# The triangular inverse of the chunked delta rule on GpSimd, with twelve half jobs for the first segment

**Profile.** One profiled execution on the slowest core, in us unless ns is written; L12 is line 12 of the kernel. 1 busy time (PEld: TensorE's weight loads), 2 busy tenths in 40 slices (PEclk: granted clock), 3 DMA queues, 4 the chain that ended last, 5 costly groups with the idle time before them and its releaser, 6 DMA issues.

```text
span 1641.7 us, 27251 instructions
## 1 busy us (share of the span) xinstructions
PE 1532.3 (93%) x11338; PEld 1341.1 (82%) x11338; DVE 985.2 (60%) x1713; ACT 700.3 (43%) x1088; POOL 62.2 (4%) x84
## 2 busy tenths in 40 slices
PE   4998978999989998888999999899999999999997
PEld 3786777999877676666778877689999999999986
DVE  4765998787565647687956454666543434434653
ACT  5655534534546314345313244556531413224455
POOL 0000100000000040010000000000000000000000
PEclk9999989999899989999999999999999999999999
DMA  6254435233123433522331213333333333233322
GB/s 200 85 146 123 112 98 149 77 90 86 40 63 91 83 76 82 135 79 77 92 104 46 81 34 88 109 111 116 104 89 91 90 91 85 86 88 91 95 68 87
DMA packets 282511, 153.41 MB, mean 93 GB/s; under 512 B 37428, under 2 KB 273132, under 8 KB 282381
## 3 DMA queue, kind: packets, MB, share of 16 engines
q1 hardware_dynamic: 282245, 151.15, 32.6%
q10 hardware_dynamic: 144, 0.52, 0.1%
HBM read 135.06 MB, written 17.00 MB: 93 GB/s over the span
## 4 chain that ended last, share of the span: by engine, by line
PE 71%; DVE 13%; ACT 7%; issue 4%; DMA 3%; SPq 1%; POOL 1%; DVEq 0%; ACTq 0%; POOLq 0%
PE ps L1384 59%; PE ps L1528 3%; DVE of L2095 2%; PE ps L1562 2%; PE ps L1556 2%; DVE w_lo L1732 1%; DVE Xp L2010 1%; DMA qt<-qkv_dram 1%; DVE prod L2009 1%; PE ps L1518 1%; DMA Lp<-lt_dram 1%; POOL VnM L977 1%; PE ps L1609 1%; PE ps L1472 1%; ACT w_hi L1003 1%
## 5 line engine op out<-in xcount | busy, mean ns | idle before, releaser
L1003 ACT ACTIVATE w_hi<-w_raw 128x1024 fp32r<-128x1024 f32 (+3 forms) x258 | 231.5, 900 | 225.4 <-DMA w_raw<-in_w_down 112.2
L1732 DVE TENSOR_TENSOR w_lo<-w_raw,w_hi 128x1024 fp32r<-128x1024 f32 (+3 forms) x258 | 266.2, 1032 | 76.8 <-ACT w_hi L1003 75.8
L1384 PE MATMUL ps<-hh_hi,w_hi 128*128 128x256 f32 (+1 forms) x960 | 178.1, 328 | 7.3 <-DVE yb L1784 3.5
L1384 PE MATMUL ps<-hh_lo,w_hi 128*128 128x256 f32 (+1 forms) x960 | 179.8, 327 | 0.0
L1384 PE MATMUL ps<-hh_hi,w_lo 128*128 128x256 f32 (+1 forms) x960 | 176.1, 326 | 0.0
L2095 DVE SCALAR_TENSOR_TENSOR of<-gl,wdw,of 128x512 f32<-128x512 f32 x240 | 174.2, 766 | 1.1
L1384 PEld LDWEIGHTS ps<-hh_hi,w_hi 128*128 128x128 f32 x960 | 145.1, 189 | 25.9 <-issue 8.3
L1384 PE MATMUL ps<-u_hi,w_hi 128*128 128x512 f32 (+2 forms) x768 | 154.1, 336 | 12.8 <-DVE xT L1770 4.6
L1770 DVE TENSOR_TENSOR xT<-xT,ps 128x512 f32<-128x512 f32 (+2 forms) x152 | 83.9, 552 | 131.0 <-PE ps L1384 130.8
L1384 PEld LDWEIGHTS ps<-hh_hi,w_lo 128*128 128x128 f32 x960 | 146.7, 190 | 15.1 <-issue 1.5
L1384 PEld LDWEIGHTS ps<-hh_lo,w_hi 128*128 128x128 f32 x960 | 145.8, 190 | 14.5 <-issue 1.3
(11 more groups left out here) (289 smaller groups left out, 1931.8 us busy)
## 6 DMA issues: line engine op xcount, KB each, us to landing
w_raw<-in_w_up SPq DMA_DIRECT2D x64, 512.0 KB, 4.0
w_raw<-in_w_in SPq DMA_DIRECT2D x48, 512.0 KB, 4.1
w_raw<-in_w_down SPq DMA_DIRECT2D x64, 256.0 KB, 2.6
w_raw<-in_w_down SPq DMA_DIRECT2D x32, 512.0 KB, 4.1
w_raw<-in_w_out SPq DMA_DIRECT2D x16, 512.0 KB, 4.1
w_raw<-in_w_ple_gate SPq DMA_DIRECT2D x16, 512.0 KB, 4.1
qt<-qkv_dram SPq DMA_DIRECT2D x8, 768.0 KB, 6.0
xin<-in_x_prompt SPq DMA_DIRECT2D x8, 512.0 KB, 6.5
```

The costliest lines, as they stand in the source:

```text
L1003: nc.scalar.activation(w_hi[job.slot][:, 0:job.kts, 0:job.m], w_raw[job.slot][:, 0:job.kts, 0:job.m], ACT.Copy).then_inc(w_hid, 1)
L1384: last = nc.tensor.matmul(dst, weights[w][:, k, 0:m], rows[:, lo:hi], start=n == 0, stop=n == size - 1)
L1732: nc.vector.tensor_tensor(w_lo[job.slot][:, 0:job.kts, 0:job.m], w_raw[job.slot][:, 0:job.kts, 0:job.m], w_hi[job.slot][:, 0:job.kts, 0:jo ...
```

**Timings so far.**

- median of 3 runs: 1643.57 us (1642.87 to 1647.38)
- span of the profiled execution: 1641.7 us
- PE busy: 1532.3 us (93%)
- DVE busy: 985.2 us (60%)
- ACT busy: 700.3 us (43%)
- POOL busy: 62.2 us (4%)
- inverse of the first segment, from clearing `Xp` to the issue of its store: 208.3 to 253.5 us
- inverse of the second segment, likewise: 741.4 to 819.8 us

**Task.**

```python
lmat = jnp.where(strict, jnp.einsum('bhncd,bhnmd->bhncm', k_beta, k) * decay, 0.0)
tmat = lax.linalg.triangular_solve(eye + lmat, jnp.broadcast_to(eye, lmat.shape),
                                   left_side=True, lower=True, unit_diagonal=True)
u = jnp.einsum('bhncm,bhnmd->bhncd', tmat, v_beta)
w = jnp.einsum('bhncm,bhnmd->bhncd', tmat, k_beta * jnp.exp(gc)[..., None])
# then a scan over the chunks; in parallel a causal depthwise convolution of width 31;
# then output projection, MLP, embedding gate
```

**Patch.** The stages `inv0` and `inv` go from VectorE's list to GpSimd's, with the same operations and a semaphore of GpSimd's own for the chain. `vector_load` no longer counts them, so `conv` hands the taps to other slots. The columns of the first segment are spread over 12 slots instead of 10, and what follows them starts two slots later; the second segment keeps 24.

```diff
         own = {"tok": 1.6, "sc": 5, "pr": 1.7, "c1": .7, "c2": .6, "gsq": .9, "gno": .9, "got": 1, "cm": 1, "cs": 1, "dc": 5, "op": 1,
-               "sp": .9, "tap": 1, "pe": .6, "inv0": 2.4}
+               "sp": .9, "tap": 1, "pe": .6}
         for stage in side[h]:
             work += own.get(stage[0], 0)
-            if stage[0] == "inv":
-                work += sum(inverse_work(c) for c in range(stage[2], stage[3])) / 350
...
-    h = inverse(0, h, 10)
+    h = inverse(0, h, 12)
...
+            step = Chain(pool, pch).step
+            def inverse_start(s):
+                step(nc.gpsimd.memset(Xp[:, :], 0.0))
+                step(nc.gpsimd.memset(Xp[:, 0:C * C:C + 1], 1.0))
+
+            def inverse_columns(s, first, end):
+                pool.wait_ge(lt_ld, 32 * (s + 1))
+                if first == 0:
+                    step(nc.gpsimd.tensor_tensor(Lm, Lm, bc(rates[:, :], 1, C), ALU.mult))
+                for c in range(first, end):
+                    n = C - 1 - c
+                    pr = prod[:, 0:(c + 1) * n].rearrange("p (m j) -> p m j", j=n)
+                    step(nc.gpsimd.tensor_tensor(pr, bc(Xm[:, 0:c + 1, c], 2, n), bc(Lm[:, c, c + 1:C], 1, c + 1), ALU.mult))
+                    ins = nc.gpsimd.tensor_tensor(Xm[:, 0:c + 1, c + 1:C], Xm[:, 0:c + 1, c + 1:C], pr, ALU.subtract)
+                    if c < C - 2:
+                        step(ins)
+                    else:
+                        ins.then_inc(inv, 1)
...
-            def inverse_start(s):
-                step(nc.vector.memset(Xp[:, :], 0.0))
...
-            def inverse_columns(s, first, end):
-                dve.wait_ge(lt_ld, 32 * (s + 1))
...
```

More of the change, by code:

```diff
@@ L614, in build @@
         b6, b7 = sem("bank6_free"), sem("bank7_free")
-        dch, ach = sem("dve_chain"), sem("act_chain")
+        dch, ach, pch = sem("dve_chain"), sem("act_chain"), sem("pool_chain")
         x_ln, x_xs, x_tr, x_hi, x_lo = (sem(n) for n in ("x_ln", "x_scaled", "x_tr", "x_hi", "x_lo"))
@@ L988, in sample @@
                         mask(2 * (k - 7) + q)
-            stages = {"dk": logits, "sc": key_norms, "lp": clear_blocks, "c1": decay, "sp": sample}
+            step = Chain(pool, pch).step
+            Xm = Xp[:, :].rearrange("p (m c) -> p m c", c=C)
+            Lm = Lp[:, :].rearrange("p (m c) -> p m c", c=C)
+            def inverse_start(s):
[14 more added lines that the diff above has]
+                        ins.then_inc(inv, 1)
+            stages = {"dk": logits, "sc": key_norms, "lp": clear_blocks, "inv0": inverse_start, "inv": inverse_columns,
+                      "c1": decay, "sp": sample}
             for h in range(SLOTS):
@@ L1993, in decayed @@
                 nc.vector.tensor_tensor(LQ[0:w, v, :, :, :], found, bc(D_[0:w, :, :], 2, 2), ALU.mult).then_inc(g_lq, 1)
-            Xm = Xp[:, :].rearrange("p (m c) -> p m c", c=C)
-            Lm = Lp[:, :].rearrange("p (m c) -> p m c", c=C)
-            def inverse_start(s):
-                step(nc.vector.memset(Xp[:, :], 0.0))
-                step(nc.vector.memset(Xp[:, 0:C * C:C + 1], 1.0))
-            def inverse_columns(s, first, end):
-                dve.wait_ge(lt_ld, 32 * (s + 1))
[L2004 to L2014, removed]
             def new_values(t, b):
@@ L2143, in _ @@
             stages = {"vec": vectors, "his": histories, "xs": scale_rows, "x": rows_lo, "abt": logits, "ga": softplus_in, "gm": gate_rows,
-                      "tok": norm_sums, "sc": scaled, "pr": decayed, "inv0": inverse_start, "inv": inverse_columns, "c1": new_values,
+                      "tok": norm_sums, "sc": scaled, "pr": decayed, "c1": new_values,
                       "c2": new_state, "gsq": gate_sum, "gno": gate_norm, "got": gate_out, "sp": sample, "tap": tap, "dc": sample_taps,
```

**Outcome.** The kernel needs nearly the same time, 0.39% more.

The kernel became slower: 1650.26 us against 1642.86 us before (medians of 14 runs each), a ratio of 1.0039 with a 95% interval of 1.0022 to 1.0055, so 6.4 us of 1642.86 us (3.6 to 9.0 us). (The medians lie 7.4 us apart; the ratio goes by all runs.) The execution that the profile shows is one of the quicker ones after, with a span of 1642.5 us; what follows reads where the time lies, and the runs say how much.

The account below looks back on a forecast made before the run. TensorE was taken to bound the kernel nearly everywhere, except around the first inverse, where late VectorE work held it back. About 7 us back in the first segment and 2 us in the second gave 1634 us, range 1624 to 1646 us.

Parts of the forecast that it names:

- late VectorE work holds TensorE back around the first inverse: From 205 to 255 us VectorE is busy 47.0 of 50 us, TensorE only 39.7; late VectorE work delays weights and evictions.
- The gain to be had: Time won by taking the columns off VectorE: about 7 us in the first segment and 2 us in the second.
- The bound by TensorE's idle time around the inverses: TensorE can win no more than its idle time: 10.3 + 5.2 us around the first inverse, 6.3 us in the second.
- GpSimd's time for the inverse: Per segment, 31 + 7 us for 62 operations and 3 us scaling, about 41 us; with gaps 45 to 50 us.
- about in its turn: Store of the inverse: twelve half jobs at TensorE's pace take about 48 us, so it should come about when due.
- the taps would fill the hole: Taps are handed out anew and fill part of VectorE's freed time, so not all 21.2 us per segment comes back.
- the second segment has time to spare: The second segment's inverse can run slower on GpSimd, since its columns took nearly 80 us before.
- The way to a slower end: GpSimd needs 60 us or more, its store holds SyncE's queue and weight loads, TensorE waits some 10 us longer: about 1652 us.

**Why the prediction was wrong.**

The main cause of the 6.4 us: on GpSimd the first segment's inverse takes 64 us, its store goes at 277.0 us instead of 253.5 us, and twelve half jobs, two more than before, do not cover that. SyncE stands for 14.3 us at the store, the matmuls that read the inverse start 19.6 us later than before, and from 255 to 300 us TensorE is busy for 29.65 us instead of 39.84 us. With the first inverse cut to 20 of its 31 columns, so that the store could go at 263.5 us, the kernel took 1633.4 us, by the ratio to the kernel before on the same chip 10.5 us less, though VectorE was as full as in the changed kernel. With the columns of both segments replaced by clears just as long, which leave VectorE's taps at their speed, it took 1635.9 us, and with nothing in their place 1618.5 us: 19.5 us by the ratios, of which the trace shows 18.0 us at the first store. (The clears also slow some copies of VectorE, from 183 to 960 ns, so not all of it need be the store's.) Against this cost, and some 11 us that VectorE's slowed operations cost in the second segment, stands the gain of taking the columns off VectorE, 24.5 us when nothing takes their place, and 6.4 us are left.

Point by point:

- That late VectorE work holds TensorE back around the first inverse was right: with the inverse on GpSimd and the taps left where they were, TensorE was busy for 45.6 us from 205 to 255 us, where it was 39.7 us before. The gain to be had was forecast too small: without the columns on either engine the kernel is 24.5 us faster than before, where 9 us were forecast. The bound by TensorE's idle time around the inverses was too narrow. Without the columns TensorE also gained 4.0 us from 400 to 740 us and 3.0 us from 825 to 1200 us, and its busy time as a whole fell from 1532.4 to 1522.9 us, at a mean granted clock of 0.974 instead of 0.968. That the taps' leaving those stretches did this is likely, and not shown.
- **The step that failed is GpSimd's time for the inverse**, forecast at 45 to 50 us from its other operations (0.49 us for 128 elements, 0.86 us for 256). It measured 64 us: columns 53.8 us, gaps 4.8 us, scaling 5.7 us. The rows were taken as GpSimd's own speed, and no term stood for VectorE beside it. Undisturbed, an operation of 255 elements takes 0.66 us and one of 31 takes 0.25 us; by a straight line through these the 62 operations with 10,912 elements would take 32 us, with gaps and 2.4 us of scaling 39 us, an estimate. Beside a VectorE that reads two SBUF tensors the operations of 255 elements take about 1.0 us. With the 55 taps beside the first inverse left out, the inverse took 52 us.
- From it followed the second wrong step, that the store would come "about in its turn" because twelve half jobs are about 48 us. That left out, too, that the chain can't begin before `Lp` has landed, at 212.6 us, 11.2 us after GpSimd was ready. Without the columns SyncE came to the store at 255.5 us, 43 us later: the estimated 39 us would just have fitted, and the forecast 45 to 50 us would already have been 2 to 7 us late.
- The prediction saw that the taps would fill the hole, but not that they would do so just where GpSimd reads, 45 instead of 31 of them from 215 to 275 us, and would take 1024 ns each instead of 745 ns. Of the 47 us taken off VectorE in the two segments (42 us of columns, the rest start and scaling), only 19 us show in its busy time. Against clears of the same length the disturbed VectorE costs another 11 us, but in the second segment: in the first TensorE waits for the store in any case, and the matmuls behind it start at 282.9 us in the changed kernel and at 282.8 us with the clears.
- With the taps where they were, and the inverse on GpSimd, the kernel took 1641.8 us, no different from before: TensorE was then on time and waited 19.4 us for the stored inverse. Around the first inverse, relieving VectorE without an early store mostly lengthens that wait.
- That the second segment has time to spare was right: with its inverse alone on GpSimd the kernel took 1638.7 us, 3.9 us (1.1 to 6.7 us) less than before, where 2 us were forecast, though its taps were slowed too (939 ns).
- The way to a slower end that the prediction named, a GpSimd of 60 us or more whose store holds SyncE's queue, is what happened, at 1650 us where it said 1652 us; it was given too small a chance. That the time came so near is partly luck: it took the gain as lost and TensorE's longer wait as some 10 us, while the runs show a gain of up to 24.5 us, and costs of 18 us at the first store and about 11 us in the second segment.

What is not settled: how much of the late store's cost in the changed kernel is TensorE's direct wait for the inverse (6.3 us) and how much the weight loads held behind it. No run parted the two; with clears in place of the columns, where TensorE came on time, the direct wait was 16.6 us. The shares are rough: the places come from profiles of single executions, and the times have intervals of several us.

**What to carry to other kernels.**

Before work is moved from VectorE to GpSimd, look at what VectorE will do in the same stretch: if it reads two SBUF tensors, both engines' operations get longer (here the taps by a third, 1024 instead of 745 ns, and the columns' operations by two thirds, 53.8 us where 32 us are the estimate), and a scheduler that fills the freed slots with such work makes it so. Price the moved chain by disturbed operations, begin it where its input lands, and compare its end with the turn of its consumer in every queue it passes; where the consumer has slack, as in the second segment, the move paid (3.9 us), and where it has none, a chain that is off VectorE's list can still set the end.

**What the runs showed of the hardware.**

- GpSimd's two-input f32 operation of 255 elements took 0.64 to 0.68 us alone. The Trainium skill's "GPSIMD Engine Reference", section "Elementwise — side-by-side cycle accounting", gives 4497 ns for 2048 elements, 2.2 ns for one; the 1024 elements of the scaling took 2397 ns here, 2.3 ns for one, when VectorE disturbed little, and 5735 ns beside the taps.
- GpSimd's clears of 1024 elements (0.96 us) did not slow two-input taps (741 ns), but a VectorE copy of 128x32 beside them took 960 ns; in the kernel before it took 183 ns.
- After TensorE's 6.3 us of waiting for the inverse, its first 16 matmuls took 3.68 us; in the kernel before, with no such wait ahead of them, the same 16 took 1.89 us. With clears in place of the columns, and a wait of 16.6 us, they took 3.67 us, and without columns, with no wait, 1.89 us. From 283 to 286.5 us the granted clock was 0.50 (1.2 GHz), after TensorE had been busy for 0.7 of 7 us; from 262.5 to 265.5 us before the change it was 1.00 (2.4 GHz). So that wait cost 1.8 us more in these matmuls than its own length.
